# Moving six transfers at the head of the program from SyncE's queue to GpSimd's

**Trace summary.** One profiled execution on the slowest core, in us unless ns is written; L12 is line 12 of the kernel. 1 busy time (PEld: TensorE's weight loads), 2 busy tenths in 40 slices (PEclk: granted clock), 3 DMA queues, 4 the chain that ended last, 5 costly groups with the idle time before them and its releaser, 6 DMA issues.

```text
span 262.6 us, 2340 instructions; the slowest of 8 cores (259.8 to 262.6 us)
## 1 busy us (share of the span) xinstructions
PE 198.1 (75%) x907; PEld 77.3 (29%) x907; DVE 87.4 (33%) x190; ACT 53.7 (20%) x101; POOL 3.2 (1%) x16
## 2 busy tenths in 40 slices
PE   0799849899999899999347484895665766667665
PEld 0333414343234344565011121231111212212124
DVE  1159968530416658990341203110100020100004
ACT  1356422342652142220200004100000010100000
POOL 3000000000000000000000000000000000000000
PEclk9999997999999999999959998699999999999999
DMA  6999999999999999999999999999999999999982
GB/s 153 296 338 345 336 352 337 350 335 348 344 339 337 318 322 328 351 348 337 354 326 327 361 343 343 343 326 326 343 347 334 352 337 338 338 352 337 339 286 70
DMA packets 13535, 85.57 MB, mean 326 GB/s; under 512 B 1648, under 2 KB 2192, under 8 KB 4947
## 3 DMA queue, kind: packets, MB, share of 16 engines
q1 hardware_dynamic: 13254, 85.20, 96.2%
q10 hardware_dynamic: 270, 0.22, 0.3%
HBM read 85.16 MB, written 0.26 MB: 325 GB/s over the span
## 4 chain that ended last, share of the span: by engine, by line
DMA 59%; PE 30%; SPq 4%; DVE 3%; ACT 3%; issue 1%; ACTq 0%
PE bank L758 14%; DMA ring<-w_out 13%; DMA ring<-w_ada 12%; DMA ring<-w_ffn_up 12%; DMA ring<-w_down_end 11%; DMA ring<-w_down 11%; SPq L315 3%; PE bank L850 2%; PE bank L851 2%; PE bank L905 1%; PE bank L963 1%; PE bank L964 1%; PE bank L999 1%; DVE junk L553 1%; PE bank L827 1%
## 5 line engine op out<-in xcount | busy, mean ns | idle before, releaser
L758 PE MATMUL bank<-ring,u 128*64 128x512 f32 (+2 forms) x288 | 64.6, 569 | 19.8 <-DMA ring<-w_ffn_up 10.3
L553 DVE CUSTOM_DVE_ANT_0 junk<-ring,csilu,lane 128x1024 f32<-128x1024 f32 x32 | 41.0, 1283 | 16.6 <-DMA ring<-w_ada 16.1
L758 PEld LDWEIGHTS bank<-ring,u 128*64 128x64 f32 x288 | 23.4, 140 | 58.0 <-issue 18.9
L758 PE MATMUL bank<-ring,fT 128*64 128x512 f32 (+1 forms) x136 | 21.6, 450 | 10.0 <-DMA ring<-w_down 9.6
L735 DVE TENSOR_TENSOR sg<-sg,bank 128x512 f32<-128x512 f32 (+1 forms) x3 | 1.9, 644 | 51.9 <-ACT sg L530 51.9
L758 PE MATMUL bank<-ring,csb 128*64 128x512 f32 x64 | 15.5, 605 | 0.0
L758 PEld LDWEIGHTS bank<-ring,fT 128*64 128x64 f32 x136 | 8.0, 136 | 22.9 <-DMA ring<-w_down 11.8
L532 ACT ACTIVATE fT<-bank 128x512 f32<-128x512 f32 (+1 forms) x3 | 1.7, 563 | 63.6 <-PE bank L1057 63.6
L758 PE MATMUL bank<-ring,oAT 128*64 128x512 f32 x16 | 5.5, 823 | 7.4 <-DMA ring<-w_br 7.2
L765 PE MATMUL bank<-V,ones 1*128 1x512 f32 x4 | 3.7, 1089 | 7.9 <-DMA V<-in_rows 7.9
L395 ACT ACTIVATE u<-u,mod,gs 128x512 f32<-128x512 f32 x8 | 6.5, 814 | 14.7 <-DVE gs L560 14.7
(11 more groups left out here) (189 smaller groups left out, 191.0 us busy)
## 6 DMA issues: line engine op xcount, KB each, us to landing
ring<-w_ada SPq DMA_DIRECT2D x16, 1024.0 KB, 20.8
ring<-w_down SPq DMA_DIRECT2D x9, 1024.0 KB, 30.3
ring<-w_gate SPq DMA_DIRECT2D x8, 1024.0 KB, 26.1
ring<-w_ffn_gate SPq DMA_DIRECT2D x8, 1024.0 KB, 33.1
ring<-w_ffn_up SPq DMA_DIRECT2D x8, 1024.0 KB, 33.7
ring<-w_ga SPq DMA_DIRECT2D x4, 1024.0 KB, 17.7
ring<-w_gb SPq DMA_DIRECT2D x4, 1024.0 KB, 16.4
ring<-w_br SPq DMA_DIRECT2D x4, 1024.0 KB, 25.1
```

Of the source, the lines that this page charges most:

```text
L553: product = nc.vector.tensor_tensor_reduce(out=junk[:], in0=w[:, n * D:(n + 1) * D], in1=csilu[:], scale=1.0, scalar=bcol[:, b_at + at + k ...
L758: last = mm(dst[half * T:(half + 1) * T, 0:n], left, w[:, half * n:(half + 1) * n], start=start, stop=stop)
```

**Old kernel.**

| what | value |
|---|---|
| time of the profiled execution | 264.34 us |
| span of the profiled core, first to last instruction | 262.6 us (cores 259.8 to 262.6) |
| TensorE, VectorE, ScalarE, GpSimd busy | 75%, 33%, 20%, 1% |
| moved | 85.57 MB, mean 326 GB/s |
| the chain that ended last | DMA 59%, PE 30%, SPq 4%, DVE 3%, ACT 3% |
| mean granted clock of TensorE on that core | 0.968 |

**Computes.**

```python
mod = silu(c) @ w_ada + b_ada
shift1, scale1, gate1, shift2, scale2, gate2 = split(mod, 6)
u = rms_norm(x, g_mix) * (1 + scale1) + shift1
qa, ka, va, q_lat, kv_lat, gpre_a, gpre_b = split(u @ w_in)
y_a = sliding_window_gqa(qa, ka, va, ...) @ w_br_a
y_b = latent_attention(q_lat, kv_lat, ...) @ w_br_b
h = x + gate1 * ((sigmoid(gpre_a) * y_a + sigmoid(gpre_b) * y_b) @ w_out)
u = rms_norm(h, g_ffn) * (1 + scale2) + shift2
out = h + gate2 * ((silu(u @ w_ffn_gate) * (u @ w_ffn_up)) @ w_ffn_down)
```

**Modification.** The loop that issues the two halves of x, and inside it the three small transfers, and the transfer of the gate rows behind it, leave the head of SyncE's program and stand at the head of GpSimd's, ahead of its memsets. SyncE's program begins with the loop over the slabs. The transfers, their order among themselves and their semaphores stay the same.

```diff
--- before.py
+++ after.py
@@ -300,14 +300,6 @@
 
         @block.sync
         def _(sp):
-            for n in range(2):
-                k = slice(n * KT // 2, (n + 1) * KT // 2)
-                sp.dma_start(u[:, k, :], x_t[:, k, :]).then_inc(x_in[n], 16)
-                if n == 0:
-                    sp.dma_start(first_rows, rows[:, 0:ROW_GATES]).then_inc(c_in, 16)
-                    sp.dma_start(lane[:, 0:L_IDENT], per_lane[:, 0:L_IDENT]).then_inc(lane_in, 16)
-                    sp.dma_start(mask_row, mask_a[:, 0:A_GROUP, :]).then_inc(mask_in, 16)
-            sp.dma_start(gate_rows, rows[:, ROW_GATES:]).then_inc(rows_in, 16)
             for at, (name, i, width, _) in enumerate(ORDER):
                 if at >= RING:
 
@@ -320,6 +312,14 @@
 
         @block.gpsimd
         def _(pool):
+            for n in range(2):
+                k = slice(n * KT // 2, (n + 1) * KT // 2)
+                pool.dma_start(u[:, k, :], x_t[:, k, :]).then_inc(x_in[n], 16)
+                if n == 0:
+                    pool.dma_start(first_rows, rows[:, 0:ROW_GATES]).then_inc(c_in, 16)
+                    pool.dma_start(lane[:, 0:L_IDENT], per_lane[:, 0:L_IDENT]).then_inc(lane_in, 16)
+                    pool.dma_start(mask_row, mask_a[:, 0:A_GROUP, :]).then_inc(mask_in, 16)
+            pool.dma_start(gate_rows, rows[:, ROW_GATES:]).then_inc(rows_in, 16)
             pool.memset(bias_diag[:], 0.0).then_inc(diag_clear, 1)
             pool.memset(eps[:], EPS).then_inc(set_done, 1)
             pool.memset(ones[:], 1.0).then_inc(set_done, 1)
```

**Estimate beforehand.** The DMA engines were taken to set the pace, at 320 to 346 GB/s from 9 us on. The earlier slab start and costless delays summed to 264.2 - 0.6 + 0 = 263.6 us, range 262.1 to 265.1.

**Effect.** Run time went up by 0.63%.

The changed kernel takes 265.63 us in the median of 8 runs (264.27 to 267.2), the kernel before 263.93 us in as many beside it (263.54 to 265.02): a ratio of 1.0063 with a 95% interval of 1.0035 to 1.0091, so slower by 0.6%, about 1.7 us. The range forecast ended at 265.1 us. Every ratio here leaves out the rare execution in which one die's cores ran longer at a lower clock, so it can differ a little from the ratio of the medians.

A forecast was written before the change was run, and what follows sets the result against it.

The forecast's parts named there:

- DMA sets the pace, and the end moves with the start of the stream or with a stop in it: Whole kernel: DMA share is 1.00 from 9 us on, so only the stream's start or a later stop moves the end.
- Starting the slabs 3 us earlier wins 0.6 us: Head of the stream: SyncE's first slab near 0.8 us instead of 3.79 wins 0.6 us, at most about 2.2.
- The second half of x comes some 3 us later: Start of the kernel: x shares the engines with slabs, so its second half, copied at 13.41 us, comes perhaps 3 us later.
- VectorE's idle time takes up most of the shift: VectorE before the later modulation slabs: idle time (1.89 us at 35.34 us) absorbs most of the delay of x.
- About 10 us of work is always queued, so a microsecond or two of delay costs nothing: Slab ring: slots freed a microsecond or two later cost 0, as about 10 us of DMA work was always queued.
- GpSimd's later memsets cost nothing: GpSimd's start: its memsets come later at no cost, since TensorE's first product waits for the rows anyway.
- The way to slower: GpSimd's transfers go out slowly, x and c come 10 us late, the queue runs dry once: about 267 us; slower, chance 0.15.

**Why the prediction was wrong.**

**The main cause.** The kernel is 1.7 us slower because x and the row of c, no longer ahead of the weight slabs but beside them, land 9 to 12 us later, and this delay ends in a stop of the DMA stream. The weights pass through a ring of 13 slots that SyncE fills in order. At one place it stands still for 17 us in both kernels, until TensorE has made the values from the `kv_up` slab and so freed its slot. TensorE is now 5.9 us late there, and SyncE finds 0.2 to 0.7 MB still to be moved instead of 1.7 to 2.7 MB. The DMA engines then idle 1.2 us between 84 and 111 us in the mean of the cores, as much as the two traced executions lie apart (264.34 and 265.57 us). The medians lie 1.7 us apart; the other 0.5 us isn't explained. The cores also moved less between 111 and 127 us with busy engines, 335.2 against 345.2 GB/s, which would be 0.5 us; nothing shows whether that is it. With the lateness alone, made in SyncE's own queue by three slabs issued ahead of x, the kernel took 268.04 us, 1.0068 of the time before on that chip; with x as late, but VectorE relieved of most of one of its two products per slab (the shift summed over 64 of 1024 columns, 0.28 us instead of 1.28), it took 265.79 us, 0.9995 of it.

**DMA sets the pace, and the end moves with the start of the stream or with a stop in it.** Right. From 127 us at the latest the chain that ended last is nearly all waiting for slabs in both kernels, and the loss is a stop.

**Starting the slabs 3 us earlier wins 0.6 us.** Wrong: nothing. SyncE's first slab went out at 0.82 instead of 3.79 us, and the cores moved 4.1 MB in the first 16 us both times. The low rate of the first 9 us (209 GB/s in the mean before, 214 after) wasn't owed to slabs being absent. The Trainium skill, "DMA: Bandwidth & Descriptors", section "Issuing engines are not separate DMA queues", says that starting transfers from several engines at once saves only the sequencer's time; the trace agrees, 254.8 against 255.5 GB/s.

**The second half of x comes some 3 us later.** This is the step that failed. It came 11.5 us later (13.41 to 24.86 us on the slowest cores). Equal shares would have made it some 4 us: 2.2 MB of x and rows beside as much of slabs are through at about 17 us. In fact the slabs, issued from 0.82 us on, took the larger part: GpSimd's queue moved 1.09 MB of the 3.95 in the first 16 us, 28%, and 1.07 of 3.08 in the next 9, 35%. This isn't a trait of the software queue: issued from ScalarE's hardware queue, the two halves of x were in use at 18.1 and 28.3 us on the slowest core; issued from GpSimd with SyncE held back until the first half was in, at 8.8 and 13.5, and that kernel took 266.33 us, 1.0018 of the time before. The Trainium skill, "DMA: Bandwidth & Descriptors", section "SWDGE vs HWDGE vs iDMA", has each DMA engine take turns between the queues that hold work; the trace agrees that both advance together, but the turns didn't come out as equal bytes here (28% and 35% for GpSimd's queue).

**VectorE's idle time takes up most of the shift.** Too little: VectorE began the normalising 8.3 us late and TensorE the values 5.6 us late on those cores, so 2.7 us were made good. That is the size of the 3 us shift that was reckoned with, and a third of the one that came. In the changed kernel VectorE runs one product after the other from 36 to 52 us.

**About 10 us of work is always queued, so a microsecond or two of delay costs nothing.** The depth was wrong. It was read from the quickest landing, 13.5 us, less the slab's own 3 us; but a landing has more in it than the queue (a 64 KB piece of the output took 1.6 us at the end of the kernel before). Counted in bytes, 2.4 MB or 7 us lay in the queue when the slot of `kv_up` came free before, and 0.6 MB or 1.9 us after. Nor can all of it be used up: no core with 0.9 MB (about 3 us) or more left at that issue had a dip, and every one with 0.7 MB or less did. So the lag that the stream could bear was some 4 us, an estimate from 7 less 3; a lag of 3.3 us cost nothing that was measured, 5.9 us cost 0.6%.

**GpSimd's later memsets cost nothing.** Right: they end at 7.1 us instead of 3.3, and TensorE's first product waits for the row of c until 16.8.

**The way to slower.** What came true is the way to slower that the prediction named: x and c some 10 us late, the queue dry while slots wait. It was priced at 267 us, against 265.63 measured, and given 0.15. The slow issue from GpSimd that it blamed wasn't the reason: with the same transfers on ScalarE's queue the kernel took 1.0105 of the time before, more than with GpSimd's. The trace already held what would have raised that chance: SyncE standing still from 63.7 to 80.9 us.

**What to carry to other kernels.**

In this stream-bound kernel the first transfers of the one queue went ahead of the slabs; moved to a second queue beside megabytes of prefetch, they got a third of the bytes or less, and the order that the single queue gave for nothing was lost. Start bulk prefetch behind what the first computation needs, whichever engine issues it. Before delaying a consumer of a ring, find the longest stretch in which the issuing engine stands still and count the bytes issued less the bytes moved at its end. That, and not a landing time, bounds the lag that the stream can bear; take off what must still be queued when the next slab is issued, here about 1 MB or 3 us.

**What the runs showed of the hardware.**

- GpSimd's transfers took it 0.50 to 0.70 us each to issue (3.3 us for six), SyncE's 0.33 to 0.84 us at the head of the program. With no slab ahead or beside, the first half of x landed 7.5 us from GpSimd's issue; at the head of SyncE's queue it landed 7.8 us from its issue (core 5 of each).
- Beside the queue of the slabs GpSimd's software queue moved 28 to 35% of the bytes; ScalarE's hardware queue moved 1.19 MB of 3.95 in 16 us, its tables among them, and 1.12 of 3.73 in the next 11, 30% both times.
- From the issue of a slab into an almost empty queue until the engines were at work again some 2 us passed: issued at 87.34 us, share 0.04 from 89.0 to 89.5 us and 0.64 in the half microsecond behind. The queue didn't run dry on all 16 engines at once: from 87 us on the shares of that core's half microseconds were 0.82, 0.28, 0.37, 0.16 and 0.04.
